# A layer step on eight cores: the heads' products in split parts, with GpSimd at work on the queries

## The edit

The operands of the head products become fp32r parts. ScalarE makes the high parts of the states, probabilities, scaled queries and values. GpSimd now scales the queries and makes the low parts of states and queries; VectorE makes the low parts of probabilities and values. Each product is done in three passes over 258 columns. ScalarE's and VectorE's evacuation of the first v block moves behind the weight split of the next step. Some tiles share memory (`vhi` and `pr_hi` with the tables of the gating unit), and the load of `ga_ring` moves behind the last head.

```diff
+                def head_parts(h):
+                    pool.wait_ge(head_hi, 3 * h + 1)
+                    nc.gpsimd.tensor_tensor(Sh_lo[h % 2][:, :, :, 0:DE], Sh[h % 2][:, :, :, 0:DE], Sh_hi[:, :, :, 0:DE].bitcast(F32),
+                                            ALU.subtract).then_inc(head_lo, 1)
+                    for d in range(2):
+                        pool.wait_ge(sc_made, 2 * h + d + 1)
+                        last = nc.gpsimd.tensor_tensor(qs[:, d, :, :], qT[:, HT * h:HT * (h + 1), CTXO:TOK],
+                                                       sc[:, d, :].unsqueeze(1).broadcast_to([P, HT, OWN]), ALU.mult)
+                    last.then_inc(qs_made, 1)
+                    pool.wait_ge(head_hi, 3 * h + 3)
+                    nc.gpsimd.tensor_tensor(qs_lo[:, :, :, :], qs[:, :, :, :], qs_hi[:, :, :, :].bitcast(F32), ALU.subtract).then_inc(head_lo, 1)
...
+                    elif s.kind == "v":
+                        block_done(act, s)
+                        if s.j == 0:
+                            act.wait_ge(yb32, KT)
+                        nc.scalar.activation(vhi[:, :, s.j, 0:DH], b[:, 0, :].rearrange("p (c n) -> p c n", c=2), ACT.Copy).then_inc(v_hi, 1)
...
+                def state_high(h):
+                    if h:
+                        act.wait_ge(hn_made, h)
+                    act.wait_ge(sh_loaded[h % 2], 16 * (h // 2 + 1))
+                    nc.scalar.activation(Sh_hi[:, :, :, 0:DE], Sh[h % 2][:, :, :, 0:DE], ACT.Copy).then_inc(head_hi, 1)
+                def head_high(h):
+                    act.wait_ge(p_made, 2 * h + 2)
...
+                    nc.scalar.activation(pr_hi[:, :, :], pr[:, :, :], ACT.Copy).then_inc(head_hi, 1)
+                    act.wait_ge(qs_made, h + 1)
+                    nc.scalar.activation(qs_hi[:, :, :, :], qs[:, :, :, :], ACT.Copy).then_inc(head_hi, 1)
...
-                    if i:
+                    if i and i - 1 != FIRST["v"]:
                         evacuate(STEPS[i - 1])
...
+                    if ("scores", (i - LATE - 6) // 2) in HOOKS[i]:
+                        state_high((i - LATE - 6) // 2)
+                    for name, arg in HOOKS.get(i - 1, []):
+                        if name == "scores":
+                            head_high(arg)
+                    if i - 1 == FIRST["v"]:
+                        evacuate(STEPS[i - 1])
...
-                        pe.wait_ge(p_made, 2 * h + 2)
-                        pe.wait_ge(qs_made, h + 1)
+                        pe.wait_ge(head_lo, 3 * (h + 1))
                         pe.wait_ge(v_made, h + 1)
-                        pe.wait_ge(sh_loaded[h % 2], 16 * (h // 2 + 1))
...
-                                    nc.tensor.matmul(out, pr[:, d, lo:lo + P], vN[:, c, h, :], start=(k == 0), stop=False)
+                                    for q, (l, r) in enumerate(PASSES):
+                                        nc.tensor.matmul(out, (pr_hi, pr_lo)[l][:, d, lo:lo + P], (vhi, vlo)[r][:, c, h, :],
+                                                         start=(k == 0 and q == 0), stop=False)
                                 for a in range(HT):
-                                    last = nc.tensor.matmul(out, qs[:, d, a, t * P:(t + 1) * P], Sh[h % 2][:, d, a, :],
-                                                            start=False, stop=(a == HT - 1))
+                                    for q, (l, r) in enumerate(PASSES):
+                                        last = nc.tensor.matmul(out, (qs_hi, qs_lo)[l][:, d, a, t * P:(t + 1) * P],
+                                                                (Sh_hi, Sh_lo[h % 2])[r][:, d, a, :], start=False, stop=(a == HT - 1 and q == 2))
...
-                        nc.vector.tensor_copy(vN[:, 0:2, s.j, 0:DH], b[:, 0, :].rearrange("p (c n) -> p c n", c=2))
-                        nc.vector.tensor_copy(vN[:, 2, s.j, 0:DH], b[:, 1, 0:DH]).then_inc(v_made, 1)
...
+                        nc.vector.tensor_copy(vN[:, 0, s.j, 0:DH], b[:, 1, 0:DH])
+                        dve.wait_ge(v_hi, s.j + 1)
+                        nc.vector.tensor_tensor(vlo[:, :, s.j, 0:DH], b[:, 0, :].rearrange("p (c n) -> p c n", c=2),
+                                                vhi[:, :, s.j, 0:DH].bitcast(F32), ALU.subtract).then_inc(v_made, 1)
...
-                        for d in range(2):
-                            dve.wait_ge(sc_made, 2 * h + d + 1)
-                            last = nc.vector.tensor_tensor(qs[:, d, :, :], qT[:, HT * h:HT * (h + 1), CTXO:TOK],
-                                                           sc[:, d, :].unsqueeze(1).broadcast_to([P, HT, OWN]), ALU.mult)
-                        last.then_inc(qs_made, 1)
...
                     for name, arg in MID.get(i, []):
                         hook(name, arg)
+                    for name, arg in HOOKS.get(i - 1, []):
+                        if name == "scores":
+                            dve.wait_ge(head_hi, 3 * arg + 2)
+                            nc.vector.tensor_tensor(pr_lo[:, :, :], pr[:, :, :], pr_hi[:, :, :].bitcast(F32), ALU.subtract).then_inc(head_lo, 1)
+                    if i - 1 == FIRST["v"]:
+                        evacuate(STEPS[i - 1])
```

More of the change, by code:

```diff
@@ L268, in build @@
         kT = sb(late, "kT", [P, KT, NK])
-        vN = sb(late, "vN", [P, OWNC + 1, H, DE])
+        vN = sb(late, "vN", [P, 1, H, DE])
+        vlo = sb(late, "vlo", [P, OWNC, H, DV], F32R)
         qT = sb(late, "qT", [P, KT, TOK])
-        Sh = [sb(late, f"Sh{s}", [P, 2, HT, DE]) for s in range(2)]
+        Sh, Sh_lo = zip(*(raw_and_part(late, f"Sh{s}", [P, 2, HT, DV]) for s in range(2)))
         gateA, yahi = raw_and_part(late, "yahi", [P, KT, TOK])
@@ L274, in build @@
         mg_sum, mglo = raw_and_part(late, "mglo", [P, KT, TOK])
-        ga_ring = [sb(late, f"ga_ring{s}", [P, 2, TOK]) for s in range(2)]
+        Sh_hi, ga_all = same_place(late, ("Sh_hi", [P, 2, HT, DV], F32R), ("ga_all", [P, 2, 2, TOK], F32))
+        ga_ring = [ga_all[:, s, :, :] for s in range(2)]
         haT, yalo = raw_and_part(late, "yalo", [P, KT, TOK])
@@ L279, in build @@
         sel_raw, sel = same_place(late, ("sel_raw", [SROWS, H, P], F32), ("sel", [SROWS, H, P], F32R))
[L280 to L283, removed]
+        with ExitStack() as st:
+            vhi = sb(st, "vhi", [P, OWNC, H, DV], F32R)
+            pr_hi = sb(st, "pr_hi", [P, 2, 3 * P], F32R)
+        tables, at, cut = sb(late, "tables", [P, OWNC * H * DV + 6 * P]), 0, []
+        for width in (TOK, P, CTXO, TOK):
+            cut.append(tables[:, at:at + H * width].rearrange("p (h t) -> p h t", h=H))
+            at += H * width
+        bsr, wsT, wsC, wss = cut
         Gb = sb(late, "Gb", [P, 2, OWN])
         sc = sb(late, "sc", [P, 2, OWN])
-        pr = sb(late, "pr", [P, 2, 3 * P])
-        qs = sb(late, "qs", [P, 2, HT, OWN])
+        pr, pr_lo = raw_and_part(late, "pr", [P, 2, 3 * P])
+        qs, qs_lo = raw_and_part(late, "qs", [P, 2, HT, OWN])
         hn = sb(late, "hn", [P, OWNC, DH])
         den = sb(late, "den", [P, 4, 2])
-        zs = [sb(late, f"zs{s}", [P, 2, TOK]) for s in range(2)]
+        qs_hi, zs_all = same_place(late, ("qs_hi", [P, 2, HT, OWN], F32R), ("zs_all", [P, 2, 2, TOK], F32))
+        zs = [zs_all[:, s, :, :] for s in range(2)]
         vss = sb(late, "vss", [P, 2, OWNC + 1])
@@ L330, in build @@
         x_loaded = [sem(f"x_loaded{u}") for u in range(4)]
-        sq_done, tree_step, tree_done, ss_done, ms_done, pow_done, bcast_done, xhat_done, h32_done, hhi_done, h_ready, half_made = (
+        sq_done, tree_step, tree_done, ss_done, ms_done, pow_done, bcast_done, xhat_done, h32_done, hhi_done, h_ready = (
             sem(n) for n in ("sq_done", "tree_step", "tree_done", "ss_done", "ms_done", "pow_done", "bcast_done", "xhat_done",
-                             "h32_done", "hhi_done", "h_ready", "half_made"))
+                             "h32_done", "hhi_done", "h_ready"))
         first_sq, first_tree, pair32, pair_hi, pair_ready = (sem(n) for n in ("first_sq", "first_tree", "pair32", "pair_hi", "pair_ready"))
@@ L342, in build @@
         kT_made, v_made, vb_made = sem("kT_made"), sem("v_made"), sem("vb_made")
+        v_hi, head_hi, head_lo = sem("v_hi"), sem("head_hi"), sem("head_lo")
         late_loaded = {n: sem(f"late_{n}") for n in ("ws", "more", "q", "o", "u", "gb", "xown")}
@@ L539, in _ @@
             def _(pool):
-                nc.gpsimd.memset(neghalf[:, :], -0.5).then_inc(half_made, 1)
-                pool.wait_ge(half_made, 1)
+                nc.gpsimd.memset(neghalf[:, :], -0.5).then_inc(c_zero, 1)
                 steps_of_tree = 0
                 nc.gpsimd.memset(csil[:, :, :], 0.0).then_inc(c_zero, 1)
+                pool.wait_ge(c_zero, 2)
                 def tree(u):
@@ L614, in _ @@
                 after(4)
-                pool.dma_start(Sh[0][:, :, :, :], state_d[0]).then_inc(sh_loaded[0], 16)
+                pool.wait_ge(cm_made, 1)
```

(46 more changed lines are left out.)

## What the kernel has to compute

```python
S = jnp.einsum('bhctd,bhcsd->bhcts', q, k) * jnp.exp(Dm - m_t[..., None])
sc = jnp.exp(a - m_t)
num = jnp.einsum('bhcts,bhcsv->bhctv', S, v) + sc[..., None] * jnp.einsum('bhcvk,bhctk->bhctv', Cs, q)
den = jnp.sum(S, axis=-1) + sc * jnp.einsum('bhck,bhctk->bhct', ns, q)
h = num / jnp.maximum(jnp.abs(den), jnp.exp(-m_t))[..., None]
```

## The kernel as it stood

| | us |
|---|---|
| median of 3 runs (824.74 to 826.11) | 825.3 |
| profiled execution, its own time | 826.5 |
| span of its slowest core (cores: 822.0 to 824.9) | 824.9 |
| TensorE matmul busy | 796.0 (96%) |
| VectorE busy | 388.2 (47%) |
| ScalarE busy | 275.1 (33%) |
| GpSimd busy | 76.9 (9%) |

### Its profile

How to read it: one execution, slowest core, us unless ns; L and a number is a source line. 1 busy time by engine, 2 the same in 40 slices (tenths; PEclk the granted TensorE clock), 3 DMA queues, 4 the chain that set the end, 5 groups by cost and what they waited for, 6 DMA issues and landing times.

```text
span 824.9 us, 13165 instructions; the slowest of 8 cores (822.0 to 824.9 us)
## 1 busy us (share of the span) xinstructions
PE 796.0 (96%) x5064; PEld 714.0 (87%) x5064; DVE 388.2 (47%) x657; ACT 275.1 (33%) x403; POOL 76.9 (9%) x74
## 2 busy tenths in 40 slices
PE   3799999999999999999999999999999999999995
PEld 1499999999988888888888888887999999999995
DVE  1665777967631224322522233313354745576763
ACT  1256777686530112110310121111335313232342
POOL 0035543300000000000000000000010000000001
PEclk9699999999999999999999999999999999999997
DMA  8999888657850003100310024300477554445851
GB/s 263 333 254 301 243 213 236 184 170 189 200 168 1 1 1 102 52 1 1 103 49 3 1 81 147 104 0 7 131 219 226 158 156 129 121 121 136 180 166 54
DMA packets 29885, 107.39 MB, mean 130 GB/s; under 512 B 3544, under 2 KB 3800, under 8 KB 28544
## 3 DMA queue, kind: packets, MB, share of 16 engines
q1 hardware_dynamic: 26208, 90.44, 38.6%
q0 software_dynamic: 3328, 14.85, 6.2%
q10 hardware_dynamic: 288, 1.26, 0.6%
HBM read 97.22 MB, written 9.32 MB: 129 GB/s over the span
## 4 chain that ended last, share of the span: by engine, by line
PE 93%; DMA 3%; SPq 2%; DVE 1%; issue 0%; ACT 0%; DVEq 0%; POOL 0%; ACTq 0%; POOLq 0%
PE blk L899 37%; PE blk L944 31%; PE blk L915 8%; PE side L1027 5%; DMA mod_b<-w_mod 2%; PE side L1065 2%; PE side L1063 1%; SPq L486 1%; DMA wlo_raw<-w_units 1%; PE side L1044 1%; PE side L999 1%; PE blk L881 1%; PE blk L869 1%; PE side L1085 1%; PE blk L859 0%
## 5 line engine op out<-in xcount | busy, mean ns | idle before, releaser
L899 PE MATMUL blk<-whi,hrem 128*128 128x512 f32 x896 | 283.1, 392 | 0.0
L899 PEld LDWEIGHTS blk<-whi,hrem 128*128 128x128 f32 x896 | 168.3, 188 | 37.7 <-issue 1.7
L1260 DVE TENSOR_TENSOR wlo<-wlo_raw,whi 128x1024 fp32r<-128x1024 f32 x111 | 140.3, 1283 | 87.2 <-ACT whi L666 84.5
L899 PE MATMUL blk<-wlo,hrem 128*128 128x512 f32 x448 | 174.9, 390 | 0.0
L944 PE MATMUL blk<-hown,whi 128*128 128x272 f32 (+1 forms) x848 | 170.0, 296 | 0.0
L666 ACT ACTIVATE whi<-wlo_raw 128x1024 fp32r<-128x1024 f32 x111 | 114.7, 1052 | 76.9 <-DMA wlo_raw<-w_units 76.8
L944 PEld LDWEIGHTS blk<-hown,whi 128*128 128x128 f32 x848 | 136.6, 188 | 0.1
L944 PE MATMUL blk<-hown,wlo 128*128 128x272 f32 (+1 forms) x424 | 128.1, 302 | 0.0
L1348 DVE SCALAR_TENSOR_TENSOR kslot<-blk,ew,kslot 128x256 fp32r<-128x256 f32 x56 | 27.0, 483 | 214.8 <-ACT vslot L717 214.8
L715 ACT ACTIVATE kslot<-blk,ew 128x256 fp32r<-128x256 f32 x56 | 26.5, 474 | 259.2 <-PE blk L899 244.0
L899 PEld LDWEIGHTS blk<-wlo,hrem 128*128 128x128 f32 x448 | 84.2, 188 | 17.2
(11 more groups left out here) (275 smaller groups left out, 953.5 us busy)
## 6 DMA issues: line engine op xcount, KB each, us to landing
wlo_raw<-w_units SPq DMA_DIRECT2D x111, 512.0 KB, 5.0
hrem_raw<-x_rem SPq DMA_DIRECT2D x14, 512.0 KB, 8.2
mod_a<-w_mod SPq DMA_DIRECT2D x12, 512.0 KB, 15.1
own_d<-stage SPq DMA_DIRECT2D x20, 272.0 KB, 6.0
wlo_end_raw<-w_units SPq DMA_DIRECT2D x9, 512.0 KB, 6.3
hrem_raw<-w_gate SPq DMA_DIRECT2D x4, 1024.0 KB, 7.7
run_state<-state POOLq DMA_DIRECT2D x4, 514.0 KB, 6.7
state_d<-run_state POOLq DMA_DIRECT2D x4, 514.0 KB, 6.8
```

The costliest lines, as they stand in the source:

```text
L899: last = nc.tensor.matmul(b[:, c, :], hrem[l][:, 2 * s.g + c, K, :], w_part(r, n)[:, k * 512:(k + 1) * 512], start=(K == 0 and q == 0), st ...
L1260: nc.vector.tensor_tensor(w_part(1, n), w_raw(n), w_part(0, n).bitcast(F32), ALU.subtract).then_inc(w_split, 1)
```

## Measured

The kernel now needs 3.4% more time.

The changed kernel takes 853.0 us (median of 4 runs, 851.87 to 854.62) against 825.59 us: ratio 1.0335, 95% interval 1.0316 to 1.0353, so slower by 27.4 us. The first two lines are from the page of the kernel after; the third, in the form of the earlier trace rows (busy us, mean ns, idle before), is the GpSimd group of before, unchanged; the fourth is the first operand group of the head products.

A forecast was written before the change was run, and what follows sets the result against it. It took TensorE, matmul after matmul in the stage of the heads, as the bound. Terms -4.3 + 2.3 + 0.5 + 0.7 + 1.2 gave +0.4 us, so 825.7 us, range 821.8 to 829.2.

The forecast's parts named there:

- Saved: 14 f32 products of 6.08 us become 42 fp32r products of 5.0 us: In the stage of the heads, one head's products on TensorE fall from 6.08 to 5.0 us, 4.3 us off the path.
- Added: 0.7 us before the first v block, and waits of 1.2, 0.5 (two heads) and 2.3 us: Late values' evacuation holds the v block 0.7 us; products wait 1.2 (first head), 0.5 (middle two together), 2.3 us (last).
- GpSimd's operation at 1.9 us: In making the heads' low parts, GpSimd's 128x1024 operation was taken at its average of 1.9 us.
- The parts behind the weight splits as the reason of the waits: Between scores and products, ScalarE and VectorE make parts after their weight splits; the last head's stall was put at 2.3 us.
- The tail is matmul again, so it shifts with this: After the heads, the rest of the kernel was taken as matmul-bound, moving by the heads' sum of +0.4 us.

## Afterwards

### Why the prediction missed

The forecast was 825.7 us with a range up to 829.2; the kernel took 853.0. The main cause of the 27.4 us: GpSimd's new tensor operations make VectorE stand still, and with the parts behind the weight splits that delay falls straight into TensorE's wait for the head products, 20.1 us in all. With GpSimd's three operations per head given to VectorE the kernel took 835.5 us, with the parts made ahead of the weight splits instead 838.4, with both 826.2, against 825.7 for the kernel before on the same chip. Of the 28.1 us by which the spans of the two profiled executions differ, 20.1 are these waits and 2.6 the head products, 27.6 us in all for 24.9; 1.7 stand before the first head's scores, 0.9 in small pieces up to the end of the last head, and 2.8 behind the last head, half of it in one block of 114 products that takes 16.05 us at a granted clock of 0.89 for 14.61 at 1.00.

- *Saved: 14 f32 products of 6.08 us become 42 fp32r products of 5.0 us, 4.3 us over four heads.* The size was right where the clock held: with both edits the products lasted 5.2 to 5.3 us, 4 us less in all. In the changed kernel they last 6.7 to 7.3 us, since the granted clock is 0.50 to 0.55 when TensorE starts again after waits of 3.0 to 7.5 us. The forecast let TensorE wait and put the clock behind the waits at nothing, without a reason: this term failed too.
- *Added: 0.7 us before the first v block, and waits of 1.2, 0.5 (two heads) and 2.3 us, 4.7 us in all.* Measured: 2.4, then 3.1, 7.1 (4.05 and 3.02) and 7.5, or 20.1 us. This is the step that failed. The chains were added up with VectorE's operations at their old lengths and GpSimd as an engine beside it that takes nothing from VectorE. In the trace a VectorE subtraction with both operands in SBUF takes 4.11 us for 0.43 while GpSimd runs its operations. VectorE's standing sums to 14.7 us: 2.3 in the 16-element copy, 10.2 in the subtractions, 2.2 in the last weight split. The copy, which holds the first v block, takes 0.17 us with nothing of a head on GpSimd, and the block then does not wait. One wait added on GpSimd, which lets the subtractions go first, took 9.1 us of standing out of them; about 6 us came back in operations further down the chain, and the kernel still became 7 to 13 us faster (840.2 to 846.3 us).
- *GpSimd's operation at 1.9 us.* That was the mean of a group that mixes shapes; the 128x1024 subtraction takes 2.37 us, and 2.77 where it starts while a VectorE subtraction is still running. VectorE takes 1.22 us for the same one.
- *The parts behind the weight splits as the reason of the waits.* A true cause: with GpSimd's work given to VectorE and the list order kept, 7.1 us of waits are left, 5.1 of them at the last head, for the 4.7 and 2.3 of the forecast. VectorE's added operations are in this: the last of these waits ends with the low part of the queries, 1.1 us behind that of the probabilities.
- *"The tail is matmul again, so it shifts with this."* It shifts when the heads get slower, not when they get faster: with both edits the lead of 1.35 us at the end of the last head is gone some 45 us later. TensorE waits 1.06 us for a weight unit there, and the next unit lands no earlier than before (786.8 for 786.6 us) though its load starts 1.5 us earlier. That the weight stream sets the pace there is read from these two traces; no run tested it, nor whether the loads that the change moves behind the last head slow the stream.

Not settled: of the 12 us between both edits and the kernel with the list order alone mended, how much is VectorE's standing and how much GpSimd's slower low part of the queries; and where the 1.7 us before the first head's scores come from.

The Trainium skill, page "SBUF — State Buffer", section "SBUF: two separate sides", states that VectorE and GpSimd take a shared port pair as an exclusive lock for a whole instruction, VectorE's side when it has two SBUF inputs or runs in a 2-port mode. The trace agrees: the subtraction with two SBUF inputs stood 3.7 us, while operations with an operand in PSUM (0.88 us for two, beside GpSimd) kept their pace. The Trainium skill, page "GPSIMD Engine Reference", section "3.1 Elementwise — side-by-side cycle accounting", puts GpSimd at 1.96 times VectorE's time for an f32 addition of two tensors with 2048 elements. The trace agrees: the undisturbed subtraction of 1024 elements per partition takes 2.37 us against 1.22, about 1.9 times.

### What to carry to other kernels

An idle GpSimd is not free help: before giving it tensor work, look up in the trace which VectorE operations run at the same time with all operands in SBUF, and price those on the chain with a standing of up to GpSimd's whole back-to-back stretch. If the work must stay there, a wait that lets VectorE's short operations on the chain go first can pay: one such wait gave 7 to 13 us here, though VectorE's standing fell by only 3 us: what counted was where on the chain it stood. And where a change makes TensorE wait a few microseconds, price the products behind the wait at the lower clock as well.

### What the runs showed of the hardware

- One VectorE subtraction of 0.43 us stood through the rest of one GpSimd operation and the two behind it (690.53 to 694.64): it did not get in between operations that GpSimd issued back to back.
- It works the other way too: GpSimd's low part of the states took 2.37 us alone and 3.40 us when it started at 745.80 behind a VectorE split that was running until 746.96.
- A VectorE copy with one SBUF operand, 16 elements per partition, stood as well (2.48 us; the 16-element scaling behind it took 0.16).
- After waits of 3.02, 3.14, 4.05 and 7.51 us the granted clock was about half (0.50 to 0.55) for the first 3.2 to 4.6 us of the products, which made a head 1.4 to 2 us longer than at the full clock. In the runs with shorter waits, heads behind waits of 0.1 to 1.7 us lasted 5.3 us (granted clock 1.00 behind waits of 0.4 and 1.6 us with nothing of a head on GpSimd).
